# Hybrid attention layer on eight cores: the value projection first, high and low parts of x written in eight pieces with the norm's weight as scale

## The chip, the cores and the metric

The kernel runs on one Trainium2 chip as the same program on its 8 cores, each with its own data. A core has TensorE (matmuls), VectorE, ScalarE, GpSimd and SyncE (SP), which work from separate in-order instruction streams and meet through semaphores, 16 DMA engines, an on-chip memory of 128 partitions, and PSUM, eight banks into which matmuls accumulate. The metric is the device time of the slowest core, in microseconds (us).

## The reference, cut to what matters

```python
def rmsnorm(x, g):
    xf = x.astype(jnp.float32)
    xf = xf * lax.rsqrt(jnp.mean(xf * xf, axis=-1, keepdims=True) + EPS)
    return (xf * g.astype(jnp.float32)).astype(x.dtype)
...
    h = rmsnorm(x, g_mix)
    z = jnp.einsum('btd,dn->btn', h, w_in) + b_in    # q_a k_a v_a q_b k_b v_b forget gates
...
    ya = sink_attention(q, kband, vband, bias, mask, sink)     # sliding window
    yb = fox_attend(qs, kb, vb, cq, c, q_pos, k_pos)           # forgetting attention
    merged = sigmoid(ga) * (ya @ w_oa) + sigmoid(gb) * (yb @ w_ob)
    x = x + merged @ w_out
    h = rmsnorm(x, g_ffn)
    a, u = split(h @ w_gu)
    y = rmsnorm(x + (silu(a) * u) @ w_down, g_final)
```

There are 1,024 prompt rows and 64 sample rows of width 1,024. The change concerns `h = rmsnorm(x, g_mix)` and the projections of values (v_b, with the forget logits) and queries.

## The kernel before

Each core owns 128 prompt rows and 8 sample rows (136 columns, `OWN`) for queries, gates and the feed-forward part, and computes keys and values for all rows itself. x arrives transposed, as eight blocks of 128 features (`KD`), in nine tiles: the core's own prompt rows (x_first, 128 x 8 x 136 with the sample rows), the sample tile (x_smp, 64 columns) and seven tiles of 128 rows (x 0 to x 6). `ORDER` lists them in that order as x = 0 to 8.

Keys and values are computed to full accuracy from halves. A number is split into a high part, rounded to a shorter format (`h_hi`, `w_hi`), and a low part, the rest (`h_lo`, `w_lo`); `three` then issues three matmuls for each product. One **value block** (c, x) is half c of the value columns for tile x, 24 matmuls. It waits for the tile's parts (`h_ready`) and the weight's (`lo_done`). Queries and gates use the plain numbers, in **own blocks** of eight matmuls (16 passes in the trace).

The norm's root is not applied to the halves. They hold x times the weight `g_mix`; the inverse root of a token is multiplied in when VectorE takes a block from PSUM (`values_taken`). The sum of squares of a tile is made by ScalarE (`square`), three adds of VectorE (`summed`), and a small matmul (`statistics`). For the own rows a matmul with ones spreads the sums over all partitions (L596), and `root`, `inverse` and the scaled `h_own` follow.

Preparing a tile x >= 2 goes through four engines. ScalarE squares the raw tile, GpSimd multiplies it in place by `g_mix` (L488), ScalarE rounds it (`high`, L943, one instruction of 1,024 columns), and VectorE subtracts (`low`, L1196, one instruction).

All weights and the seven x tiles come as 512 KB chunks through a ring of five slots, w_raw. SP issues them in the order of the list `CHUNKS`, each after the block, split or tile that held its slot. Before, the list begins: two query chunks, four value chunks (vb 0 to 3, each 128 value columns by 1,024 features), seven x tiles, six query chunks, three gate chunks, then keys. x_first goes through ScalarE's own DMA queue at the start; the forget weights wf_raw go through GpSimd's, after the first chunk has landed.

Every engine's order is written out by hand. TensorE before: query blocks 0 and 1 with the own sums between them, value blocks (0, 0), (0, 1), (1, 0), (1, 1), then (0, x) and (1, x) for x = 2 to 8, queries 2 to 7, three gates, the inverse roots (L626), keys. The first two queries are taken from unscaled `h_own` and multiplied by the inverse root afterwards (`query`, q_tmp).

Of the kernel before, what the change touches and what calls it, by code (L numbers as in the profile page):

```python
# [6 lines left out]
F32 = mybir.dt.float32  # L7
# [6 lines left out]
P = 128  # L14
# [45 lines left out]
Q_FIRST = 2  # L60
QUERY = [("qb", j) for j in range(4)] + [("qa", j) for j in range(4)]
CHUNKS = QUERY[:Q_FIRST] + [("vb", j) for j in range(4)] + [("x", t) for t in range(7)] + QUERY[Q_FIRST:]
# [39 lines left out]
for _j in range(Q_FIRST):  # L102
    DENSE.append((("q", _j), _j, "dve"))
# [4 lines left out]
for _j in range(Q_FIRST, 8):  # L108
    DENSE.append((("q", _j), _j % 3, "act"))
# [97 lines left out]
def build_program():  # L207
# [33 lines left out]
    with ExitStack() as ctx:  # L241
# [74 lines left out]
        q_tmp = place("q_tmp", [P, 4, OWN], at=V0)  # L316
# [66 lines left out]
        tile_scaled, smp_scaled, h_hi_done, h_ready, own_scaled = (new_sem(n) for n in ("tile_scaled", "smp_scaled", "h_hi_done", "h_ready", "own_scaled"))  # L383
        one_filled = new_sem("one_filled")
        k_ready, f_taken, bias_scaled = new_sem("k_ready"), new_sem("f_taken"), new_sem("bias_scaled")
        window_landed, clf_landed = new_sem("window_landed"), new_sem("clf_landed")
        xg_ready, q_taken = new_sem("xg_ready"), new_sem("q_taken")
# [59 lines left out]
        def _(sp):  # L447
            sp.dma_start(par[:, :], par_d).then_inc(par_landed, 16)
            for i in range(N_CHUNKS):
                if SLOT_HELD[i] is not None:  # L450
                    sp.wait_ge(*raw_free(SLOT_HELD[i]))
                elif i >= WIDE_FROM:

                    sp.wait_ge(pe_dense, EVENT[LAST_BEFORE])
# [4 lines left out]
                if i == CH["x", 0]:  # L459
# [14 lines left out]
        def _(g):  # L474
            g.wait_ge(*landed_at(CH["qb", 0]))
            g.dma_start(wf_raw[:, :, :], wf_d.rearrange("p (k h) -> p k h", k=KD)).then_inc(wf_landed, 16)
            g.wait_ge(*landed_at(CH["vb", 1]))
# [5 lines left out]
            for t in range(7):  # L483
                tile = k8(w_raw, RAW_SLOT[CH["x", t]])
                g.wait_ge(squared, t + 3)
                if t == 0:
                    g.wait_ge(par_landed, 16)
                nc.gpsimd.tensor_tensor(tile, tile, par[:, PAR["g_mix"]:PAR["g_mix"] + KD].unsqueeze(2).broadcast_to([P, KD, P]), ALU.mult).then_inc(tile_scaled, 1)  # L488
# [40 lines left out]
        def _(pe):  # L529
# [49 lines left out]
            def value_block(c, x):  # L579
# [6 lines left out]
                for k in range(KD):  # L586
                    last = three(ps[0:w, DENSE[n][1], 0:V_COLS[c][1]], h_hi[:, k, c0:c0 + w], h_lo[:, k, c0:c0 + w], hi[:, k, :], lo[:, k, :], k == 0, k == KD - 1)
# [3 lines left out]
            def query_block(i, ready=None):  # L591
                own_block(GROUP_AT["q", i], CH[QUERY[i]], h_own, ready=ready)
# [22 lines left out]
            for i in range(Q_FIRST, 8):  # L615
                query_block(i)
# [31 lines left out]
            def window_scores(u):  # L648
                b = 2 * u
                if u == 0:  # L650
                    pe.wait_ge(q_taken, Q_FIRST)
# [234 lines left out]
        def _(a):  # L886
            def split_hi(i):
# [6 lines left out]
                nc.scalar.copy(half_of(w_hi, i), k8(w_raw, RAW_SLOT[i])).then_inc(hi_done, 1)  # L894

            def queries(i):
# [3 lines left out]
                if i < Q_FIRST:  # L900
# [804 lines left out]
```

## Time and profile before

| what | core 3, the slowest |
|---|---|
| median of three runs (lowest, highest) | 391.24 us (390.13, 392.52) |
| profiled execution, its own time | 391.21 us |
| span of the profiled execution | 389.6 us |
| spans of the eight cores | 384.1 to 389.6 us |
| busy TensorE, VectorE, ScalarE, GpSimd | 365.8, 164.4, 104.6, 32.2 us |
| first matmul, first value block | 8.21, 18.97 us |
| first query after the values, first key block | 74.57, 97.85 us |

The time of an execution is 1.6 us more than its longest span. A time in brackets behind a row of the timeline is how long the engine stood idle before it, and what ended that. A matmul of plain 32-bit numbers is two passes in the trace, so an own block is 16 rows' worth. PSUM banks, slots and tiles set who may start when; the rows further down show where an engine stood idle.

### The profile page before, as it was taken

The page shows a single profiled execution, that of the slowest core. Times are in us where ns is not written, and L with a number is a line of the kernel's source. Part 1 is how long each engine was busy: PE and PEld are TensorE (multiplying, and loading weights), DVE is VectorE, ACT ScalarE, POOL GpSimd, SP SyncE. Part 2 cuts the span into 40 slices and gives each one's busy share as a digit, 9 for nine tenths or more (in the row PEclk, how much of TensorE's full clock was granted, in tenths as well). Part 3 has the DMA queues.
Part 4 walks back from the last instruction along what each step waited for, and adds up shares of the span by engine and source line. Part 5 has one row for each costly group of instructions (what it writes and reads, how often), then busy time and mean ns, then how long its engine had stood idle before and what let it go on. Part 6 is the DMA issues. An engine that isn't in the chain of part 4 may idle for free.

```text
span 389.6 us, 8230 instructions; the slowest of 8 cores (384.1 to 389.6 us)
## 1 busy us (share of the span) xinstructions
PE 365.8 (94%) x3085; PEld 349.3 (90%) x3085; DVE 164.4 (42%) x346; ACT 104.6 (27%) x223; POOL 32.2 (8%) x45
## 2 busy tenths in 40 slices
PE   1699999997999999999989999999999999999993
PEld 1599999997999999877768889999999999999992
DVE  6499989603317896425461214323222122111113
ACT  3464331136312336435444140113000000110000
POOL 0134250000100000710000000010000000000000
PEclk9989999998999999999999999999999999999997
DMA  7883237075500000799996399999999999998101
GB/s 206 294 216 115 80 101 230 6 243 183 218 0 2 0 3 1 196 342 284 317 343 220 111 262 328 329 344 341 290 325 293 283 291 277 285 286 282 59 2 58
DMA packets 22039, 78.33 MB, mean 201 GB/s; under 512 B 2856, under 2 KB 2984, under 8 KB 21864
## 3 DMA queue, kind: packets, MB, share of 16 engines
q1 hardware_dynamic: 20736, 73.91, 60.6%
q0 software_dynamic: 1120, 3.34, 3.0%
q8 instruction: 26, 0.43, 0.4%
q10 hardware_dynamic: 144, 0.56, 0.4%
q14 instruction: 13, 0.11, 0.1%
HBM read 76.18 MB, written 1.61 MB: 200 GB/s over the span
## 4 chain that ended last, share of the span: by engine, by line
PE 89%; DMA 4%; issue 2%; DVE 2%; ACT 1%; SPq 0%; DVEq 0%; ACTq 0%
PE ps L554 37%; PE ps L879 10%; PE ps L541 10%; PE ps L543 9%; PE ps L542 9%; DMA w_raw<-weights 4%; PE ps L700 2%; PE ps L669 2%; PE ps L728 2%; PE ps L776 1%; PE ps L835 1%; PE ps L722 1%; PE ps L626 1%; PE ps L816 0%; PE ps L657 0%
## 5 line engine op out<-in xcount | busy, mean ns | idle before, releaser
L554 PE MATMUL ps<-h,w_raw 128*128 128x136 f32 x704 | 81.9, 279 | 0.0
L554 PEld LDWEIGHTS ps<-h,w_raw 128*128 128x128 f32 x704 | 81.7, 190 | 0.0
L554 PE MATMUL ps<-h_own,w_raw 128*128 128x136 f32 x384 | 51.5, 294 | 11.0 <-DMA w_raw<-weights 8.2
L554 PEld LDWEIGHTS ps<-h_own,w_raw 128*128 128x128 f32 x384 | 49.2, 203 | 12.5 <-issue 12.3
L541 PE MATMUL ps<-w_hi,h_hi 128*128 128x264 f32 (+3 forms) x144 | 42.2, 293 | 3.4 <-DVE w_lo L1252 3.4
L543 PE MATMUL ps<-w_hi,h_lo 128*128 128x264 f32 (+3 forms) x144 | 41.4, 288 | 0.0
L542 PE MATMUL ps<-w_lo,h_hi 128*128 128x264 f32 (+3 forms) x144 | 41.3, 287 | 0.0
L879 PE MATMUL ps<-act,w_raw 128*128 128x136 f32 x352 | 40.9, 279 | 0.0
L879 PEld LDWEIGHTS ps<-act,w_raw 128*128 128x128 f32 x352 | 40.8, 190 | 0.0
L541 PE MATMUL ps<-h_hi,w_hi 128*128 128x384 f32 (+1 forms) x112 | 36.8, 328 | 0.0
L542 PE MATMUL ps<-h_lo,w_hi 128*128 128x384 f32 (+1 forms) x112 | 36.5, 326 | 0.0
L543 PE MATMUL ps<-h_hi,w_lo 128*128 128x384 f32 (+1 forms) x112 | 36.5, 326 | 0.0
L541 PEld LDWEIGHTS ps<-w_hi,h_hi 128*128 128x128 f32 (+1 forms) x144 | 26.9, 187 | 3.7 <-issue 3.7
L542 PEld LDWEIGHTS ps<-w_lo,h_hi 128*128 128x128 f32 (+1 forms) x144 | 27.0, 187 | 0.0
L543 PEld LDWEIGHTS ps<-w_hi,h_lo 128*128 128x128 f32 (+1 forms) x144 | 26.9, 187 | 0.0
L1152 ACT ACTIVATE silu_a<-silu_in 128x136 f32<-128x136 f32 x22 | 6.9, 316 | 65.3 <-DVE silu_in L1534 65.3
L1175 DVE TENSOR_TENSOR w_lo<-w_raw,w_hi 128x1024 fp32r<-128x1024 f32 x10 | 12.1, 1223 | 24.4 <-ACT w_hi L894 24.4
L541 PEld LDWEIGHTS ps<-h_hi,w_hi 128*128 128x128 f32 x112 | 21.0, 188 | 0.5 <-issue 0.3
L542 PEld LDWEIGHTS ps<-h_lo,w_hi 128*128 128x128 f32 x112 | 21.0, 188 | 0.0
L543 PEld LDWEIGHTS ps<-h_hi,w_lo 128*128 128x128 f32 x112 | 21.0, 188 | 0.0
L1534 DVE TENSOR_TENSOR up<-ps,rms 128x136 f32<-128x136 f32 x22 | 6.6, 299 | 32.5 <-PE ps L554 32.4
L1541 DVE TENSOR_TENSOR x<-ps,x 128x136 f32<-128x136 f32 x8 | 2.4, 300 | 35.1 <-PE ps L879 35.1
(249 smaller groups left out, 460.5 us busy)
## 6 DMA issues: line engine op xcount, KB each, us to landing
w_raw<-weights SPq DMA_DIRECT2D x132, 512.0 KB, 6.5
w_raw<-x_tiles SPq DMA_DIRECT2D x7, 512.0 KB, 4.5
window_bias_sb<-window_bias POOLq DMA_DIRECT2D x1, 1024.0 KB, 5.3
x_first<-x_own ACTq DMA_DIRECT2D x1, 544.0 KB, 4.8
x_own_sb<-x_own POOLq DMA_DIRECT2D x1, 544.0 KB, 11.6
y<-y_sb SPq DMA_DIRECT2D x2, 272.0 KB, 2.2
bv_rows<-b_values POOLq DMA_DIRECT2D x1, 260.0 KB, 6.5
x_smp<-x_sample_rows SPq DMA_DIRECT2D x1, 256.0 KB, 12.0
```

The lines of the kernel that those rows point to most:

```text
L541: nc.tensor.matmul(out, l_hi, r_hi, start=start, stop=False)
L542: nc.tensor.matmul(out, l_hi, r_lo, start=False, stop=False)
L543: return nc.tensor.matmul(out, l_lo, r_hi, start=False, stop=stop)
L554: last = nc.tensor.matmul(ps[:, DENSE[n][1], 0:OWN] if out is None else out, w[:, k, :], x[:, y, 0:OWN], start=y == 0, stop=y == len(kts) - 1)
L626: last = nc.tensor.matmul(ps[:, DENSE[n][1], P * (t % 4):P * (t % 4) + w], inv_tok[0:w, t:t + 1].broadcast_to([w, P]), ident[0:w, 0:w], st ...
L669: nc.tensor.matmul(ps[:, 2 * e + c, :], qb[rows, p, :], k_t[rows, p, cols], start=True, stop=False)
L700: last = nc.tensor.transpose(ps[:, 4 + half, P * x:P * x + P], src, ident)
L728: last = nc.tensor.matmul(ps[rows, PV_BANK[v], 0:P], v_tok[:, kt, dims], src[:, 256 * kt + P * e:256 * kt + P * e + P], start=kt == 0, sto ...
L879: last = nc.tensor.matmul(ps[:, DENSE[n][1], 0:OWN], k8(w_raw, RAW_SLOT[i])[:, t % 8, :], act[:, k, :], start=k == 0, stop=k == NFF - 1)
L1152: nc.scalar.activation(silu_a[:, j % 2, :], silu_in[:, j % 2, :], ACT.Silu).then_inc(silu_ready, 1)
L1175: nc.vector.tensor_tensor(half_of(w_lo, i), k8(w_raw, RAW_SLOT[i]), half_of(w_hi, i).bitcast(F32), ALU.subtract).then_inc(lo_done, 1)
L1534: nc.vector.tensor_tensor(dst[:, j % 2, :], ps[:, DENSE[n][1], 0:OWN], rms[:, 1, :], ALU.mult).then_inc(emptied["dve"], 1)
```

## The change

The values lead. The chunk list now begins with the four value chunks and the seven x tiles, then all eight queries. A value chunk holds 256 columns of four feature blocks instead of 128 columns of eight, so block (0, 0) can begin on vb 0 alone and waits for vb 1 half way. x_first moves to SP's queue, right behind the parameters; wf_raw is issued by GpSimd at once; the bias load `window_bias` no longer follows GpSimd's scalings but the landing of x 3.

ScalarE writes the high parts from raw x, with `g_mix` as the instruction's scale, in eight instructions of 128 columns (64 for the sample tile). VectorE writes the low parts as x times `g_mix` minus the high part, eight instructions too. GpSimd's seven scalings are gone, and a slot that held an x tile is now free when both its parts and its square are done. `h_own`, `b_q` and `inverse` move into the loop over the value tiles. All eight queries use the scaled `h_own`; `query` and q_tmp are gone. TensorE starts with 24 matmuls of ones on ones into a corner of bank 7, whose result nobody reads.

```diff
-CHUNKS = QUERY[:Q_FIRST] + [("vb", j) for j in range(4)] + [("x", t) for t in range(7)] + QUERY[Q_FIRST:]
+CHUNKS = [("vb", j) for j in range(4)] + [("x", t) for t in range(7)] + QUERY
...
             sp.dma_start(par[:, :], par_d).then_inc(par_landed, 16)
+            sp.dma_start(x_first[:, :, :], xown_d.rearrange("p (k n) -> p k n", k=KD)).then_inc(own_landed, 16)
...
                     sp.wait_ge(*raw_free(SLOT_HELD[i]))
+                    if CHUNKS[SLOT_HELD[i]][0] == "x":
+                        sp.wait_ge(squared, CHUNKS[SLOT_HELD[i]][1] + 3)
...
-            g.wait_ge(*landed_at(CH["qb", 0]))
             g.dma_start(wf_raw[:, :, :], wf_d.rearrange("p (k h) -> p k h", k=KD)).then_inc(wf_landed, 16)
...
-            for t in range(7):
-                tile = k8(w_raw, RAW_SLOT[CH["x", t]])
-                g.wait_ge(squared, t + 3)
...
-                nc.gpsimd.tensor_tensor(tile, tile, par[:, PAR["g_mix"]:PAR["g_mix"] + KD].unsqueeze(2).broadcast_to([P, KD, P]), ALU.mult).then_inc(tile_scaled, 1)
...
                 for k in range(KD):
+                    if x == 0 and k % 4 == 0:
+                        parts_ready(CH["vb", 2 * c + k // 4])
...
-            query_block(0, xg_ready)
-            pe.wait_ge(sums_ready, 1)
-            nc.tensor.matmul(ps[:, 3, 0:OWN], ones[:, :], own_sum[:, :], start=True, stop=True).then_inc(own_spread, 1)
-            query_block(1)
-            pe.wait_ge(root_ready, 1)
-            statistics(0)
-
-            parts_ready(CH["vb", 1])
+            pe.wait_ge(ones_filled, 1)
+            for _ in range(24):
+                nc.tensor.matmul(ps[:, 7, 384:512], ones[:, :], ones[:, :], start=True, stop=True)
             pe.wait_ge(wf_ready, 1)
             value_block(0, 0)
+            pe.wait_ge(sums_ready, 1)
+            nc.tensor.matmul(ps[:, 2, 0:OWN], ones[:, :], own_sum[:, :], start=True, stop=True).then_inc(own_spread, 1)
+            value_block(0, 1)
+            statistics(0)
+            value_block(1, 0)
             statistics(1)
-            value_block(0, 1)
-            parts_ready(CH["vb", 3])
-            value_block(1, 0)
             value_block(1, 1)
...
-                nc.scalar.copy(h_hi[:, :, c0:c0 + w], src).then_inc(h_hi_done, 1)
+                for k in range(KD):
+                    nc.scalar.activation(h_hi[:, k, c0:c0 + w], src[:, k, 0:w], ACT.Copy, scale=par[:, PAR["g_mix"] + k:PAR["g_mix"] + k + 1]).then_inc(h_hi_done, 1)
...
-                v.wait_ge(h_hi_done, x + 1)
-                nc.vector.tensor_tensor(h_lo[:, :, c0:c0 + w], src, h_hi[:, :, c0:c0 + w].bitcast(F32), ALU.subtract).then_inc(h_ready, 1)
+                for k in range(KD):
+                    v.wait_ge(h_hi_done, KD * x + k + 1)
+                    last = nc.vector.scalar_tensor_tensor(out=h_lo[:, k, c0:c0 + w], in0=src[:, k, 0:w], scalar=par[:, PAR["g_mix"] + k:PAR["g_mix"] + k + 1],
+                                                          in1=h_hi[:, k, c0:c0 + w].bitcast(F32), op0=ALU.mult, op1=ALU.subtract)
+                last.then_inc(h_ready, 1)
...
+                if x == 2:
+                    for k in range(KD):
+                        nc.vector.tensor_scalar(h_own[:, k, :], x_first[:, k, :], par[:, PAR["g_mix"] + k:PAR["g_mix"] + k + 1], None, ALU.mult).then_inc(xg_ready, 1)
...
+                    nc.vector.reciprocal(inverse[:, :], root[:, :]).then_inc(inverted, 1)
+                if x == 3:
...
+                    nc.vector.tensor_tensor(h_own[:, :, :], h_own[:, :, :], inverse[:, :].unsqueeze(1).broadcast_to([P, KD, OWN]), ALU.mult).then_inc(own_scaled, 1)
```

ScalarE (ACT) at the program's start, before. A row has the line, the operation, out<-in by the program's names, the size, and the semaphores it waits for (landed0 to landed4 are the slots of the ring).

```order
L960 DMA x_first<-x_own 128x1088
L962 ACTIVATE root_tok<-one 128x1 [waits one_filled]
L922 ACTIVATE sq<-x_first 128x1088 [waits own_landed]
L943 CAST h_hi<-h_own 128x8x128 [waits xg_ready]
L894 CAST w_hi<-w_raw 128x8x128 [waits landed2]
L968 ACTIVATE root<-ps,eps 128x136 [waits own_spread,dve_fill]
L894 CAST w_hi<-w_raw 128x8x128 [waits landed3]
L971 CAST w_hi<-wf_raw 128x8x8 [waits wf_landed]
L949 ACTIVATE root_tok<-ps,eps 128x1 [waits stat_done]
```

ScalarE at the program's start, now.

```order
L953 ACTIVATE root_tok<-one 128x1 [waits one_filled]
L955 CAST w_hi<-wf_raw 128x8x8 [waits wf_landed]
L935 ACTIVATE h_hi<-x_first,par 128x128 [waits par_landed,own_landed]
L935 ACTIVATE h_hi<-x_first,par 128x128 x7
L887 CAST w_hi<-w_raw 128x4x256 [waits landed0]
L887 CAST w_hi<-w_raw 128x4x256 [waits landed1]
L935 ACTIVATE h_hi<-x_smp,par 128x64 [waits smp_landed]
L935 ACTIVATE h_hi<-x_smp,par 128x64 x7
L911 ACTIVATE sq<-x_first 128x1088 [waits own_landed]
L914 ACTIVATE sq<-x_smp 128x512 [waits smp_landed]
```

The forget weights' cast now stands first, and the square of x_first has moved from the front to behind the sample tile's eight pieces.

VectorE (DVE) from the own rows on, before.

```order
L1241 TENSOR_SCALAR h_own<-x_first,par 128x136 [waits par_landed,own_landed]
L1241 TENSOR_SCALAR h_own<-x_first,par 128x136 x7
L1182 TENSOR_TENSOR sq<-sq 128x544 [waits squared]
L1184 TENSOR_TENSOR sq<-sq 128x272 [waits dve_step]
L1189 TENSOR_TENSOR own_sum<-sq 128x136 [waits dve_step]
L1196 TENSOR_TENSOR h_lo<-h_own,h_hi 128x8x128 [waits h_hi_done]
L1244 TENSOR_SCALAR b_q<-par 128x8
L1175 TENSOR_TENSOR w_lo<-w_raw,w_hi 128x8x128 [waits hi_done]
L1247 RECIPROCAL inverse<-root 128x136 [waits root_ready]
L1210 TENSOR_TENSOR q_tmp<-ps,inverse 128x136 [waits inverted,pe_dense]
L1175 TENSOR_TENSOR w_lo<-w_raw,w_hi 128x8x128 [waits hi_done]
L1252 TENSOR_TENSOR w_lo<-wf_raw,w_hi 128x8x8 [waits wf_hi_done]
```

VectorE from the own rows on, now.

```order
L1185 SCALAR_TENSOR_TENSOR h_lo<-x_first,par,h_hi 128x128 [waits par_landed,own_landed,h_hi_done]
L1185 SCALAR_TENSOR_TENSOR h_lo<-x_first,par,h_hi 128x128 [waits h_hi_done] x7
L1225 TENSOR_TENSOR w_lo<-wf_raw,w_hi 128x8x8 [waits wf_hi_done]
L1163 TENSOR_TENSOR w_lo<-w_raw,w_hi 128x4x256 [waits hi_done] x2
L1185 SCALAR_TENSOR_TENSOR h_lo<-x_smp,par,h_hi 128x64 [waits h_hi_done] x8
L1170 TENSOR_TENSOR sq<-sq 128x544 [waits squared]
L1172 TENSOR_TENSOR sq<-sq 128x272 [waits dve_step]
L1177 TENSOR_TENSOR own_sum<-sq 128x136 [waits dve_step]
```

Low parts and splits now come first, the own sums behind the sample tile's low parts, and the reciprocal and the query product have left this place.

ScalarE where the queries end and the key weights' casts (w_hi) begin, before.

```order
L906 ACTIVATE qa<-ps,b_q 128x128 [waits pe_dense]
L911 ACTIVATE qa_s<-ps,b_q 64x8 x2
L894 CAST w_hi<-w_raw 128x1024 [waits pe_dense,landed2]
L906 ACTIVATE qa<-ps,b_q 128x128 [waits pe_dense]
L911 ACTIVATE qa_s<-ps,b_q 64x8 x2
L894 CAST w_hi<-w_raw 128x1024 [waits pe_dense,landed3]
L916 ACTIVATE gates<-ps,par 128x136 [waits pe_dense]
```

The same place, now.

```order
L895 ACTIVATE qa<-ps,b_q 128x128 [waits pe_dense]
L900 ACTIVATE qa_s<-ps,b_q 64x8 x2
L905 ACTIVATE gates<-ps,par 128x136 [waits pe_dense]
L887 CAST w_hi<-w_raw 128x1024 [waits pe_dense,landed2]
L905 ACTIVATE gates<-ps,par 128x136 [waits pe_dense]
L887 CAST w_hi<-w_raw 128x1024 [waits pe_dense,landed3]
```

The cast of ka (landed2) no longer stands ahead of the last query but behind it and behind the first gate.

## Rows read from the trace of the kernel before

**Rows 1.** Cores: span and mean granted TensorE clock.

```profile
core 3: 389.6 us, clock 0.986
...
core 7: 384.1 us, clock 0.997
```

**Rows 2.** Chain of waits of core 7: start us, us, what.

```profile
90.85 2.15 PE ps L626 x18
```

**Rows 3.** Timeline, core 3, TensorE, queries on: start us, us, instructions, [idle before].

```profile
74.57 14.99 PE L554 MATMUL ps<-h_own,w_raw 128*128 128x136 f32 x128
92.24 3.53 PE L554 MATMUL ps<-h_own,w_raw 128*128 128x136 f32 x16 [2.69 <-ACT qa_s L911]
95.61 2.31 PE L626 MATMUL ps<-consts_sb,inv_tok 128*128 128x128 f32 x18
```

**Rows 4.** Timeline, core 3, TensorE, program start and value blocks.

```profile
8.21 3.96 PE L554 MATMUL ps<-h_own,w_raw 128*128 128x136 f32 x16 [8.21 <-DMA w_raw<-weights]
...
18.97 0.36 PE L541 MATMUL ps<-w_hi,h_hi 128*128 128x264 f32 x1 [3.38 <-DVE w_lo L1252]
...
32.63 0.36 PE L541 MATMUL ps<-w_hi,h_hi 128*128 128x264 f32 x1
```

**Rows 5.** Chain of waits of core 3, among the queries.

```profile
84.07 5.98 DMA w_raw<-weights
```

**Rows 6.** Windows: stretch, sum, busy PE PEld DVE ACT POOL, PEclk, DMA, GB/s.

```profile
93.00:94.00 1.00, 1.00 (x7) 1.00 (x6) 0.67 (x1) 0.97 (x3) 0.00 (x0) 0.50 0.81 299
```

**Rows 7.** DMA issues: what, queue, count, KB each, us to landing.

```profile
x_first<-x_own ACTq DMA_DIRECT2D x1, 544.0 KB, 4.8
...
par<-params SPq DMA_DIRECT2D x1, 32.0 KB, 2.8
wf_raw<-w_forget POOLq DMA_DIRECT2D x1, 32.0 KB, 6.8
```

**Rows 8.** Timeline, core 3, ScalarE, program start.

```profile
5.92 1.11 ACT L922 ACTIVATE sq<-x_first 128x1088 f32<-128x1088 f32 x1 [2.86 <-DMA x_first<-x_own]
...
13.66 1.04 ACT L894 CAST w_hi<-w_raw 128x1024 fp32r<-128x1024 f32 x1 [4.90 <-DMA w_raw<-weights]
...
17.52 0.40 ACT L906 ACTIVATE qb<-q_tmp,b_q 128x128 f32<-128x128 f32 x1 [1.26 <-DVE q_tmp L1210]
17.82 0.59 ACT L911 ACTIVATE qb_s<-q_tmp,b_q 64x8 f32<-64x8 f32 x2
```

**Rows 9.** Timeline, core 3, VectorE, start and value blocks.

```profile
2.27 2.67 DVE L1236 MEMSET negc<- 104x3136 f32 x1 [0.60 <-issue]
5.94 1.69 DVE L1241 TENSOR_SCALAR h_own<-x_first,par 128x136 f32<-128x136 f32 x8 [0.99 <-DMA x_first<-x_own]
...
15.95 1.00 DVE L1247 RECIPROCAL inverse<-root 128x136 f32<-128x136 f32 x1
...
22.34 1.28 DVE L1259 TENSOR_TENSOR h_own<-h_own,inverse 128x1088 f32<-128x1088 f32 x1
...
25.96 2.31 DVE L1182 TENSOR_TENSOR sq<-sq 128x512 f32<-128x512 f32 x1
...
31.90 0.48 DVE L1222 SCALAR_TENSOR_TENSOR v_tok<-ps,inv_tok,bv_rows 128x256 f32<-128x256 f32 x1
...
59.55 1.22 DVE L1291 TENSOR_SCALAR running<-running 8x2048 f32<-8x2048 f32 x1
60.79 0.69 DVE L1182 TENSOR_TENSOR sq<-sq 128x512 f32<-128x512 f32 x1
...
62.19 0.29 DVE L1189 TENSOR_TENSOR tile_sum<-sq 128x128 f32<-128x128 f32 x1 [0.17 <-DVE sq L1184]
62.40 1.22 DVE L1196 TENSOR_TENSOR h_lo<-w_raw,h_hi 128x1024 fp32r<-128x1024 f32 x1
...
64.01 0.92 DVE L1222 SCALAR_TENSOR_TENSOR v_tok<-ps,inv_tok,bv_rows 128x256 f32<-128x256 f32 x2
```

**Rows 10.** Weight chunks requested from 60 to 100 us (SP, L456).

```profile
DMA to landing us min/median/max: 3.6/5.9/9.5
```

More of the change, by code:

```diff
@@ L107 @@
 LAST_VALUES = DENSE[-1][0]
-for _j in range(Q_FIRST, 8):
+for _j in range(8):
     DENSE.append((("q", _j), _j % 3, "act"))
@@ L614, in _ @@
             pe.wait_ge(own_scaled, 1)
-            for i in range(Q_FIRST, 8):
-                query_block(i)
+            for i in range(8):
+                own_block(GROUP_AT["q", i], CH[QUERY[i]], h_own)
             for j in GATES_TURNOVER:
@@ L650, in window_scores @@
                 if u == 0:
-                    pe.wait_ge(q_taken, Q_FIRST)
                     pe.wait_ge(emptied["act"], EMPTIED[GROUP_AT["q", 7]][1])
@@ L993, in _ @@
                 token_root(x)
-            for i in range(2, 7):
+            a.wait_ge(bias_scaled, 1)
+            for i in range(8):
                 queries(i)
+            gate(GATES_TURNOVER[0])
             split_hi(CH["ka", 0])
-            queries(7)
+            gate(GATES_TURNOVER[1])
             split_hi(CH["va", 0])
-            gate(GATES_TURNOVER[0])
+            gate(GATES_TURNOVER[2])
             split_hi(CH["kb", 0])
-            gate(GATES_TURNOVER[1])
-            gate(GATES_TURNOVER[2])
             a.wait_ge(exp_in, 1)
@@ L1239, in _ @@
             v.wait_ge(own_landed, 16)
-            for k in range(KD):
-                nc.vector.tensor_scalar(h_own[:, k, :], x_first[:, k, :], par[:, PAR["g_mix"] + k:PAR["g_mix"] + k + 1], None, ALU.mult).then_inc(xg_ready, 1)
-            summed(0)
             low(0)
-            nc.vector.tensor_scalar(b_q[:, :], par[:, PAR["b_q"]:PAR["b_q"] + 8], SCALE, None, ALU.mult).then_inc(bias_scaled, 1)
-            split_lo(CH["vb", 0])
-            v.wait_ge(root_ready, 1)
-            nc.vector.reciprocal(inverse[:, :], root[:, :]).then_inc(inverted, 1)
-            v.wait_ge(inverted, 1)
-            query(0)
-            split_lo(CH["vb", 1])
             v.wait_ge(wf_hi_done, 1)
             nc.vector.tensor_tensor(v_part(w_lo, 0)[:, :, 2 * P:2 * P + HEADS], wf_raw[:, :, :], v_part(w_hi, 0)[:, :, 2 * P:2 * P + HEADS].bitcast(F32), ALU.subtract).then_inc(wf_ready, 1)
-            token_inverse(0)
+            split_lo(CH["vb", 0])
+            split_lo(CH["vb", 1])
+            low(1)
+            summed(0)
             summed(1)
-            nc.vector.tensor_tensor(x_smp[:, :, :], x_smp[:, :, :], par[:, PAR["g_mix"]:PAR["g_mix"] + KD].unsqueeze(2).broadcast_to([P, KD, DEC]), ALU.mult).then_inc(smp_scaled, 1)
-            query(1)
-            low(1)
-            v.wait_ge(emptied["dve"], EMPTIED[GROUP_AT["q", 1]][1])
-            nc.vector.tensor_tensor(h_own[:, :, :], h_own[:, :, :], inverse[:, :].unsqueeze(1).broadcast_to([P, KD, OWN]), ALU.mult).then_inc(own_scaled, 1)
             split_lo(CH["vb", 2])
             split_lo(CH["vb", 3])
-            token_inverse(1)
-            v.wait_ge(q_taken, Q_FIRST)
+            token_inverse(0)
             v.wait_ge(bv_landed, 16)
@@ L1589, in weight_stream @@
     for j in range(4):
-        s[CH["vb", j]] = tiles(w_in, VB + P * j)
+        columns = w_in[512 * (j % 2):512 * (j % 2) + 512, VB + 256 * (j // 2):VB + 256 * (j // 2) + 256]
+        s[CH["vb", j]] = columns.reshape(4, P, 256).transpose(1, 0, 2).reshape(P, 8, P)
     for j in range(NFF):
```

104 lines of the change are left out of this document (47 added, 57 removed).

## The prediction

> **What bounds the kernel now.** I read the spans of the cores first. Core 3 is the last with 389.6 us, core 7 the first with 384.1 [rows 1]. The profiled execution took 391.21 us, which is the median of the three runs (391.24), so I work from it and add 1.6 us to core 3's span.
>
> Then I read, in the chain of waits and in TensorE's timeline, where a core starts the key blocks, which come right behind the small matmuls of L626. Core 7 ends those at 90.85 + 2.15 = 93.0 and has 291.1 us left [rows 2]; core 3 ends them at 97.9 and has 291.7 left [rows 3]. The tails are equal within 0.6 us while the fronts differ by 4.9. So **what the front gains reaches the end**, and only the front has to be forecast.
>
> The front has three parts on TensorE of core 3. (a) Until 32.63: it waits 8.21 us for the first weight chunk, does two query blocks, waits 3.38 us for VectorE's low parts, starts the first value block at 18.97, and has block (0, 2) at 32.63 [rows 4]. (b) From 32.63 to 74.57, fourteen value blocks, 41.94 us, 3.0 each. (c) From 74.57 to 97.92, six query and three gate blocks and L626. Eight blocks take 14.99 us (1.87 each); then TensorE idles 2.69 us for ScalarE's seventh query, and the ninth block takes 3.53 us [rows 3]. The chain shows why: that query stood behind a cast whose chunk was 5.98 us on its way [rows 5].
>
> That idle is paid twice. Behind it the granted clock is 0.50, the 1.2 GHz level [rows 6], and the ninth block runs 3.53 instead of 1.87, 1.7 us more.
>
> **Part (a), worked forward.** Gone from TensorE's start are two query blocks, from the path to the values also the root and its reciprocal. What now decides is loads, ScalarE's eight pieces, and VectorE.
>
> Loads. SP's queue now carries par, x_first, vb 0, vb 1, x_smp, vb 2, vb 3. The old first chunk landed at 8.21, with x_first and par on the way beside it (1,088 KB); the old vb 0, at 2,112 KB, landed at 13.66 [rows 4, 7, 8]. x_first landed 4.8 us after its issue [rows 7], at 5.9; I keep 5.9, with 8.2 as its bound. vb 0 now ends at the same 1,088 KB: 8.2. Between 8.2 and 13.66 by bytes, vb 1 (1,600 KB) lands near 10.9, x_smp (1,856 KB) near 12.3; I take 10.4 and 12.0, with 10.9 and 13.66 as the bounds of x_smp. GpSimd's wf load is now the first thing that ScalarE waits for, with all its front behind it. It took 6.8 us under a full queue, par 2.8 under an empty one [rows 7]; issued at about 1.1 that is 3.9 to 7.9. Little is queued ahead of it then, so I take it ahead of x_first.
>
> ScalarE. A 128-column piece with a per-partition operand takes 0.40 and the next starts 0.30 later; two narrow ones take 0.59 [rows 8]. High parts of the first tile: 8 x 0.30 = 2.4 us, 5.9 to 8.3. The bounds are one cast of the same tile, 1.04, and 8 x 0.40. Cast of vb 0: 8.3 to 9.3.
>
> VectorE. A 128-column two-input instruction takes 0.29, and the next starts 0.21 later [rows 9], so the eight low pieces run in ScalarE's shadow. Low part of vb 0: 1.22, 9.4 to 10.7. **First value matmul at 10.7 instead of 18.97.** vb 1 is cast by 11.4 and low by 12.6, so block (0, 0) ends near 14.1.
>
> Then a new wait. The matmul that spreads the own sums stands between blocks (0, 0) and (0, 1) and waits for the sums; all of TensorE is queued behind it. ScalarE reaches the squares only after the pieces of the sample tile: 12.0 + 8 x 0.25 = 14.0, and the square of 1.11 [rows 8] ends at 15.1. VectorE's three adds take 62.40 - 60.79 = 1.6 [rows 9]: 16.8. TensorE idles about 2.7 us, as much as the idle behind which the clock was 0.50. I therefore count one slow stretch (+1.7). The spreading ends at 17.3, block (0, 1) at 20.3 or, slow, 22.0. Meanwhile VectorE does the sample sums and the low parts of vb 2 and vb 3 by about 20.6, so (1, 0) and (1, 1) follow at once: 25.0 and 28.1. The low pieces of the next tile are ready near 24. Block (0, 2) starts at 28.1 instead of 32.63: **-4.5 us**.
>
> The 24 warm-up matmuls (48 passes) run from 1.4 on. Even if all go at the early rate of 3.96 / 16 = 0.25 us [rows 4] they end at 13.3, block (0, 0) at 16.3, still before 16.8. They cost nothing under the cover of the wait for the sums.
>
> **Part (b).** GpSimd's scaling goes. Beside it VectorE's first add took 2.31 instead of 0.69 [rows 9], but TensorE did not wait for that here. Of a tile's 6.0 us ScalarE needs 2.4 for pieces, 1.1 for the square and a short root. VectorE needs 4.14 now (60.79 to 64.93), 1.22 of it the low part [rows 9]; with eight pieces at 0.21 it is 2.9 + 1.7 = 4.6. Beside that come the own scaling (1.69), the reciprocal (1.0) and the product (1.28), moved here, and one pass of 1.22 that was here [rows 9]. Five tiles: 5 x 4.6 + 5.2 = 28.2 against 29.9 on TensorE. It fits with little to spare: 0. If that cover goes, each 0.1 us per piece costs 4 us.
>
> **Part (c).** Eleven own blocks instead of nine: 11 x 1.87 = 20.6, and 2.1 for L626, 22.7 against 23.35: **-0.7 us**. The two extra blocks (3.7 us) are paid by the idle (2.69) and the slow block (1.7), because all eight queries now stand before the cast of ka. For that the chunks must keep up. A chunk is requested when the block that held its slot ends and is needed four blocks later, 7.4 us; the median landing of this stretch is 5.9 [rows 10]. SP's added wait for a tile's square ends a microsecond after its high pieces, and the loads behind it have a tile of slack. The 1 MB bias load comes some 30 us earlier and meets tiles that are needed 10 us later. Both 0.
>
> **Sum.** 391.2 - 4.5 - 0.7 = **386.0 us**.
>
> **Rivals.** 1. The clock stays at 2.4 GHz across the new gap: -1.7, **384.3**. For it: the gap may be shorter than 2.7. Against it: the fall after 2.69 [rows 3, 6].
>
> 2. A load of the start is late. x_smp at 13.66 moves the sums by 1.7; wf at 7.9 starts the pieces 2.2 later, of which x_smp's own lateness hides most. About +1.8: **387.8**. For it: the places of the loads are estimates from bytes alone. VectorE fills a large tile from 2.27 to 4.94 [rows 9], just when GpSimd issues wf. The Trainium skill, "SBUF — State Buffer", section "SBUF: two separate sides", says that a load issued by GpSimd cannot get its descriptors written while VectorE holds the port pair that the two share. By that rule wf would be the late one; no run so far has the two together.
>
> 3. VectorE's eight pieces do not overlap: 0.29 each, 2.3 a tile, 5 x 5.2 + 5.2 = 31.3 against 29.9: +1.4, **387.4**. For it: each piece waits for a high piece of its own. Against it: the 0.21 of [rows 9]. The Trainium skill, "VectorE: DVE Perf Modes", section on the TRN2 errata, speaks against such a cut: many small tiles pay a fixed cost each, and it advises 512 elements or more. The trace agrees on the fixed cost, 0.29 for 128 columns against 1.22 for 1,024 [rows 9].
>
> 4. **VectorE becomes the bound (slower).** The widest scalar-tensor-tensor row, 256 columns from PSUM, takes 0.48 [rows 9]. If a piece costs that, a tile takes 2.9 + 3.8 = 6.8, five take 33.8 + 5.2 = 39.0, 9.1 over TensorE: **395.1**. It begins to cost at 0.25 us per piece, has eaten the gain at 0.38 and is slower by 0.5% from 0.43 on. Against it: 128 of those columns a piece does not have.
>
> 5. The chunks do not keep up in part (c). The worst landing of that stretch is 9.5 us [rows 10], 2.1 beyond the 7.4; with a slow block behind it +3.8: **389.8**, no measurable change. For it: eleven blocks in a row drain a ring of five.
>
> 6. The change does not do what it says: the lead is lost to a wait behind the key blocks, **391**. Against it: the equal tails [rows 1, 2, 3].
>
> **How the numbers follow.** Chances: forecast 0.48, rival 1 0.12, rival 2 0.15, rival 3 0.07, rival 4 0.06, rival 5 0.07, rival 6 0.05. A measurement of this kernel can tell some 0.5%, 2 us, from no change. Faster by that (below 389.3) are the forecast and rivals 1 to 3, 0.82; within it rivals 5 and 6, 0.12; slower rival 4, 0.06. The range takes in rivals 1 to 3. Low end: rival 1 with x_smp at 10.9 (-1.1), 383.2. High end: rivals 2 and 3 together, 389.2.
>
> **What would show it.** Right: first value matmul near 10.7, an idle near 3 us before the spreading matmul and a granted clock of 0.50 behind it, block (0, 2) near 28, queries from about 70, eleven blocks without a gap, L626 ended near 92.7, ScalarE's pieces 0.30 apart and VectorE's 0.21. Wrong: gaps between value blocks put down to VectorE, a gap among the queries put down to a DMA, or tails other than 291 to 292 us.

## The result, and the profile after

The changed kernel takes 385.73 us (median of four runs, 385.6 to 386.31), the kernel before, run beside it, 391.71 (390.13 to 392.52). The ratio is 0.9855, with a 95% interval of 0.9821 to 0.989: faster by 1.1 to 1.8%. Forecast were 386.0 us and a range of 383.2 to 389.2. Some executions of every kernel run slower, with one half of the chip at a lower clock; the medians and ratios given here and below leave them out.

The profiled execution took 385.64 us. Its slowest core and the one that was slowest before ([rows 1]):

```profile
core 1: 384.1 us, clock 0.990
...
core 3: 382.3 us, clock 0.991
```

The eight cores now lie within 1.8 us of each other; before it was 5.5. TensorE's timeline on core 1 (start, duration, what it does, and in brackets the idle ahead of it with what ended that), which answers to [rows 3, 4]:

```profile
12.33 0.36 PE L539 MATMUL ps<-w_hi,h_hi 128*128 128x264 f32 x1 [2.41 <-DVE w_lo L1163]
...
17.44 0.57 PE L597 MATMUL ps<-own_sum,ones 128*128 128x136 f32 x2 [1.97 <-DVE own_sum L1177]
...
28.41 0.28 PE L539 MATMUL ps<-w_hi,h_hi 128*128 128x264 f32 x1
```

The first value block starts at 12.33 instead of 18.97 on the slowest core before, block (0, 2) at 28.41 instead of 32.63, and on core 1 the idle of 2 us ahead of the spreading matmul is there. Behind it the granted clock falls, as these windows of core 1 show (start:end, length, busy us and count of PE, PEld, DVE, ACT, POOL, then granted clock, DMA share, GB/s):

```profile
18.00:20.00 2.00, 2.00 (x11) 2.00 (x10) 1.90 (x4) 2.00 (x8) 0.00 (x0) 0.50 0.73 237
20.00:22.00 2.00, 2.00 (x14) 2.00 (x14) 0.63 (x1) 0.12 (x1) 0.00 (x0) 0.73 0.79 259
22.00:24.00 2.00, 2.00 (x19) 2.00 (x18) 0.90 (x4) 1.25 (x2) 0.00 (x0) 1.00 0.75 223
```

Core 1 is the only one of the eight on which this happened. On the seven others the idle ahead of the spreading matmul is 1.13 us or less, and the granted clock is at 0.50 in the first value block instead, behind an idle of 3.0 to 5.2 us ahead of it. Core 0, the second slowest (383.9 us), is the clearest:

```profile
13.77 0.56 PE L539 MATMUL ps<-w_hi,h_hi 128*128 128x264 f32 x1 [5.21 <-DVE w_lo L1163]
...
18.76 0.40 PE L597 MATMUL ps<-own_sum,ones 128*128 128x136 f32 x2
```

Its block (0, 2) starts at 28.11. On all cores it starts between 26.88 and 28.41.

From 30 to 70 us TensorE has no idle at all on core 1, although VectorE needs more for its low parts than I had reckoned. ScalarE's start and one tile of VectorE on core 1, each from the timeline of its engine:

```profile
7.33 0.24 ACT L955 CAST w_hi<-wf_raw 128x64 fp32r<-128x64 f32 x1 [4.57 <-DMA wf_raw<-w_forget]
7.48 2.44 ACT L935 ACTIVATE h_hi<-x_first,par 128x128 fp32r<-128x128 f32 x8
9.84 1.03 ACT L887 CAST w_hi<-w_raw 128x1024 fp32r<-128x1024 f32 x1
...
12.09 2.02 ACT L935 ACTIVATE h_hi<-x_smp,par 128x64 fp32r<-128x64 f32 x8
14.01 1.09 ACT L911 ACTIVATE sq<-x_first 128x1088 f32<-128x1088 f32 x1
```

```profile
57.57 2.19 DVE L1185 SCALAR_TENSOR_TENSOR h_lo<-w_raw,par,h_hi 128x128 fp32r<-128x128 f32 x8
59.68 0.68 DVE L1170 TENSOR_TENSOR sq<-sq 128x512 f32<-128x512 f32 x1
60.46 0.43 DVE L1172 TENSOR_TENSOR sq<-sq 128x256 f32<-128x256 f32 x1
```

ScalarE's eight pieces take 2.44, VectorE's 2.19, and the first add is back at 0.68; it had been 2.31 beside GpSimd's scaling [rows 9]. Behind the values stand eleven own blocks without a gap, from 70.26 on. L620, the old L626, ends at 92.96 on core 1, and 291.1 us are left.

### The profile page after: what moved, and what is told of

Same layout as the page of the kernel before. It is cut to its first block, busy times and chain, and to the rows that moved or that the text cites. A ratio compares the mean times of both kernels' runs of the same rounds, so it can differ in the third digit from the quotient of the medians.

```text
span 384.1 us, 8495 instructions; the slowest of 8 cores (382.3 to 384.1 us)
## 1 busy us (share of the span) xinstructions
PE 369.4 (96%) x3133; PEld 353.5 (92%) x3133; DVE 162.5 (42%) x406; ACT 116.4 (30%) x286; POOL 18.3 (5%) x38
## 4 chain that ended last, share of the span: by engine, by line
PE 91%; DMA 2%; DVE 2%; ACT 2%; issue 1%; SPq 0%; DVEq 0%; ACTq 0%
PE ps L552 40%; PE ps L872 11%; PE ps L539 10%; PE ps L541 9%; PE ps L540 9%; DMA w_raw<-weights 2%; PE ps L693 2%; PE ps L662 2%; PE ps L721 2%; PE ps L769 1%; PE ps L828 1%; PE ps L715 1%; PE ps L620 1%; PE ps L809 1%; PE ps L650 1%
## 5 line engine op out<-in xcount | busy, mean ns | idle before, releaser
L552 PE MATMUL ps<-h_own,w_raw 128*128 128x136 f32 x384 | 47.1, 281 | 0.1
L552 PEld LDWEIGHTS ps<-h_own,w_raw 128*128 128x128 f32 x384 | 45.3, 190 | 1.4 <-issue 1.2
L539 PE MATMUL ps<-w_hi,h_hi 128*128 128x264 f32 (+3 forms) x144 | 42.3, 294 | 2.4 <-DVE w_lo L1163 2.4
L935 ACT ACTIVATE h_hi<-w_raw,par 128x128 fp32r<-128x128 f32 x56 | 17.1, 392 | 0.0
```

The costliest lines, as they stand in the source:

```text
L539: nc.tensor.matmul(out, l_hi, r_hi, start=start, stop=False)
L552: last = nc.tensor.matmul(ps[:, DENSE[n][1], 0:OWN] if out is None else out, w[:, k, :], x[:, y, 0:OWN], start=y == 0, stop=y == len(kts) - 1)
L935: nc.scalar.activation(h_hi[:, k, c0:c0 + w], src[:, k, 0:w], ACT.Copy, scale=par[:, PAR["g_mix"] + k:PAR["g_mix"] + k + 1]).then_inc(h_hi ...
```

## The experiments

Three sets of four kernels were run, each set on one chip together with the kernel before. One thing must be known to read them. The granted clock of the dense stretches was 1.00 in the second set, as in the runs above, and fell to 0.81 for long parts of them in the first and the third (on core 0 of e1 from 80 to 95 us and, with breaks, from 234 on), where the kernel before took 416.5 and 413.0 us instead of 391.3. So times are compared within a set only, as a ratio to the kernel before of that set.

### Set 1: one part undone or done alone

**e1**, the kernel before with ScalarE's new order behind the value blocks, and nothing else:

```diff
-            for i in range(2, 7):
+            for i in range(2, 8):
                 queries(i)
-            split_hi(CH["ka", 0])
-            queries(7)
-            split_hi(CH["va", 0])
             gate(GATES_TURNOVER[0])
-            split_hi(CH["kb", 0])
+            split_hi(CH["ka", 0])
             gate(GATES_TURNOVER[1])
+            split_hi(CH["va", 0])
             gate(GATES_TURNOVER[2])
+            split_hi(CH["kb", 0])
```

> The kernel before, with one edit: ScalarE takes all its queries ahead of the cast of ka, as the changed kernel does; nothing leads, two query blocks still stand at the front. Theory A (the gain is mostly this order): the idle of 2.69 us ahead of the ninth block and the 1.7 us of the slow ninth block go, the first key block starts near 93.5 instead of 97.9 on the slowest core, and the time falls by about 4 us to 387, that is by two thirds or more of what the whole change gave (6.0 us). Theory B (the gain is the lead of the values): the idle moves to the next wait on the same chunk, the time stays within 1 us of the kernel before.

**e2**, the changed kernel with the old order there (the diff above turned round, for eight queries):

> The changed kernel with ScalarE's old order behind the value blocks: seven queries, cast of ka, the eighth query, cast of va, then gates and kb. Theory A (the order is most of the gain): the idle ahead of the last blocks and the slow block behind it come back, +4 us, about 390. Theory B (the lead is the gain): the chunk of ka is requested earlier relative to the queries now that there are eight of them in a row, the cast waits for nothing, and the time stays within 0.5 us of 385.7.

**e3**, the changed kernel with the spreading matmul one block later:

```diff
             value_block(0, 0)
+            value_block(0, 1)
             pe.wait_ge(sums_ready, 1)
             nc.tensor.matmul(ps[:, 2, 0:OWN], ones[:, :], own_sum[:, :], start=True, stop=True).then_inc(own_spread, 1)
-            value_block(0, 1)
             statistics(0)
```

> The changed kernel with the spreading matmul moved one value block back: (0, 0), (0, 1), then the wait for the own sums. Theory A (the wait for the sums costs its 2 us of idle and a slow clock stretch, and the front reaches the end): no idle over 1 us between block (0, 0) and block (1, 0), no granted clock near 0.50 there, block (0, 2) near 25.6 instead of 28.4, the time about 2.8 us less, near 382.9. Theory B (VectorE is late next: its low parts of the third and fourth value chunk end at 19.4 and 20.6): the idle only moves ahead of block (1, 0), the clock falls there, the gain is at most 1 us. Theory C (the value stage is bound by VectorE, so that a lead is eaten there): block (0, 2) comes early, but gaps put down to VectorE's low parts show in the value stage and the queries start no earlier than 70.

**e4**, the changed kernel without the warm-up:

```diff
-            for _ in range(24):
-                nc.tensor.matmul(ps[:, 7, 384:512], ones[:, :], ones[:, :], start=True, stop=True)
```

> The changed kernel without the 24 matmuls of ones on ones at the start. Theory A (as forecast: they cost nothing and, since the wait for the sums brings the clock down anyway, give nothing): within 0.5 us of 385.7. Theory B (they pay: without them the first value block starts at the slow early rate, 0.22 instead of 0.12 us apart): block (0, 0) ends 2 to 3 us later; the wait for the sums at 17.4 hides some of that, +0.5 to +1.5 us. Theory C (they cost, since their end stands ahead of the first value block on some core): up to 0.8 us faster.

Measured, as ratios to the kernel before: e1 0.9983 (0.9968 to 0.9998), e2 1.0013 (0.9997 to 1.0029), e3 0.9991 (0.9972 to 1.0011), e4 1.0001 (0.9979 to 1.0024). No edit moved the time by more than 0.2%, and the three that carry the lead of the values gained nothing by it. The windows of e3, core 3 (PE busy, granted clock, DMA share, GB/s), say where it went:

```profile
30.00:40.00 10.00, 10.00 (x82) 0.91 0.69 262
80.00:90.00 10.00, 10.00 (x74) 0.81 0.77 249
...
250.00:260.00 10.00, 10.00 (x74) 0.81 1.00 345
```

TensorE is busy throughout, at less clock: the value blocks, which nothing interrupts now, get 0.91 between 30 and 40 us, the eleven own blocks 0.81 (23.12 us instead of 20.55). On e1, whose value blocks still have gaps of 0.6 to 1.8 us at the start, core 3 had 1.00 from 30 to 40, and its nine blocks took 18.78 instead of 16.84. The small matmuls ahead of the key blocks end at 96.9 on core 3 of e3 and at 95.3 on core 3 of e1. So a front without idle loses its lead there to the clock. The Trainium skill, "TensorE: Matmul & The Clock Gate", section "Seeing it yourself", note on the peak-current limiter, names 13/16 of the full clock, which is 0.81, as the level at which a die is held by such a limit when three or more of its cores run dense matmuls. The rows of this set agree on the level, 0.81; those of the next set, with eight cores at the same work, show 1.00. What sets the two apart is not shown.

That the whole change is worth nothing on such a chip is likely from e2, e3 and e4, each one edit away from it, but the changed kernel itself was not run there.

### Set 2: the same at a granted clock of 1.00

The changed kernel (c0) and the first three of set 1 once more:

> The changed kernel itself, as the yardstick for the runs beside it, and to tell how far its gain holds where the granted clock falls in the dense stretches (0.81 in the queries and in the feed-forward part of the runs above, which took 416 us with every edit). Theory A (the front's gain reaches the end, whatever the clock): 1.4 to 1.6% less than the kernel before, either way. Theory B (where the clock falls to 0.81 in dense stretches, a front without idle loses it there again): 1.5% less at a granted clock of 1.00 in the feed-forward part, within 0.3% of the kernel before at 0.81.

> The kernel before with ScalarE's eight queries ahead of the cast of ka, once more. Above, the nine blocks ran without an idle (18.8 us in a row, granted clock 0.82 between 80 and 90 us), so the edit does what it should; whether the time follows was covered by the clock. Theory A (most of the gain is this order): at a granted clock of 1.00 the key blocks start 4 us earlier and the time is 387 to 388, 1% under the kernel before. Theory B (it is the lead): 390 to 391. At 0.81 both give 416.

> The changed kernel with ScalarE's old order behind the value blocks, once more. Above, the idle ahead of the last block was 0 to 1.2 us by core instead of 2.7, though the blocks ran at 0.81 and gave the chunk more time. Theory A (the order is most of the gain): idle of 1.5 to 2.7 us ahead of the tenth or eleventh block, a slow block behind it, +3 to +4 us over the changed kernel. Theory B (with the lead the chunk comes in time): within 1 us of the changed kernel.

> The changed kernel with the spreading matmul one value block later, once more. Above, the idle of 2 us was gone on all cores, and block (0, 2) began near 26, but the granted clock fell to 0.82 to 0.90 in the value stage between 30 and 50 us and gave the lead back. Theory A (the lead reaches the end where the clock stays): -2.5 us against the changed kernel, at a granted clock of 1.00 from 26 us on. Theory B (VectorE is late next): gaps in the value stage put down to VectorE, within 1 us of the changed kernel.

| kernel | median us | ratio to before (95%) | L620 ends (L626 in c1), first to last core |
|---|---|---|---|
| c0, changed | 385.41 | 0.9864 (0.9828 to 0.9901) | 90.8 to 93.2 |
| c1, new order alone | 387.42 | 0.9904 (0.9868 to 0.9939) | 90.8 to 93.3 |
| c2, lead, old order | 389.35 | 0.9953 (0.9928 to 0.9977) | 93.3 to 95.8 |
| c3, spreading later | 385.49 | 0.9849 (0.9816 to 0.9883) | 90.3 to 93.1 |

**Two thirds of the gain are ScalarE's order behind the values**, theory A of c1 and c2: that order alone gives 1.0%, the rest without it 0.5%, and together they are 1.4 to 1.5%. The intervals are wide for a share (0.6 to 1.3% and 0.2 to 0.7%), but both runs put the larger part with the order. c2 is 3.9 us over c0 by medians, as theory A had it; the profiled execution, one of the fastest of c2, accounts for 2.7 of that (longest span 386.7 to 384.0), and what the others add stays open. On its core 3, TensorE's last block and what ScalarE waited for:

```profile
91.60 2.09 PE L552 MATMUL ps<-h_own,w_raw 128*128 128x136 f32 x16 [1.71 <-ACT qa_s L900]
```

```profile
89.48 1.05 ACT L887 CAST w_hi<-w_raw 128x1024 fp32r<-128x1024 f32 x1 [4.58 <-DMA w_raw<-weights]
90.55 0.37 ACT L895 ACTIVATE qa<-ps,b_q 128x128 f32<-128x128 f32 x1
90.82 0.53 ACT L900 ACTIVATE qa_s<-ps,b_q 64x8 f32<-64x8 f32 x2
```

This is the chain of [rows 5]: a query behind a cast whose chunk is on its way. Here the clock stayed at 1.00 behind the idle; on core 5, with 2.57 us of it, it fell to 0.56 (mean of 90 to 92 us). The kernel before shows both, too. Its core 3 fell to 0.50 behind 2.69 us [rows 3, 6]; its cores 0, 6 and 7 kept 1.00, core 0 behind a longer idle:

```profile
91.76 2.09 PE L554 MATMUL ps<-h_own,w_raw 128*128 128x136 f32 x16 [2.74 <-ACT qa_s L911]
```

So "paid twice" holds for the slowest core and four others, and the length of the idle alone does not tell. In c1 the nine blocks run in one piece:

```profile
L554 PE MATMUL ps<-h_own,w_raw x144: 279/279/279, 74.0 to 90.6; 128*128 128x136 f32 x144
```

(144 matmuls on core 6, the shortest, the median and the longest all 279 ns.)

**c3 went against its theory A.** The idle ahead of the spreading matmul is gone on all eight cores, the time is the same. No gap of theory B or C appeared either. The slow stretch lies on the other side, in the first value block. Core 3 of c3, first value matmul and windows:

```profile
13.53 0.56 PE L539 MATMUL ps<-w_hi,h_hi 128*128 128x264 f32 x1 [4.12 <-DVE w_lo L1163]
```

```profile
14.00:16.00 2.00, 2.00 (x11) 0.50 1.02 282
16.00:18.00 2.00, 2.00 (x16) 0.85 1.01 104
```

TensorE had ended its warm-up 4.1 us earlier, and the first value block runs at 0.50, the 1.2 GHz level. So it is on all eight cores of c3 (idle 3.07 to 4.27), from the first matmul or at most 1.2 us behind it. But c0 had it there already on six cores of eight (idle 2.65 to 4.96). Only its core 3 (idle 1.88) has a fast first block and the slow stretch behind the wait for the sums; core 4 (idles of 2.58 and 1.58) has no slow stretch at all. Theory A had been read from one core: only cores 3 and 4 of c0 wait for the sums by more than 0.7 us. The latest block (0, 2) of the eight cores starts at 28.60 in c0 and at 28.55 in c3. The idle that was left, ahead of the first value block, led to the next two kernels.

### Set 3: the idle ahead of the first value block, and VectorE's margin

**e5** packs the front and **e6** adds ten warm-up matmuls to it (TensorE's order; ScalarE and VectorE follow as the expectation says):

```diff
             value_block(0, 0)
+            value_block(0, 1)
+            value_block(1, 0)
             pe.wait_ge(sums_ready, 1)
...
-            value_block(0, 1)
             statistics(0)
-            value_block(1, 0)
-            statistics(1)
             value_block(1, 1)
+            statistics(1)
```

```diff
-            for _ in range(24):
+            for _ in range(34):
```

> The changed kernel with the front packed: ScalarE takes the high parts of the first tile ahead of the cast of wf and the third and fourth value chunk ahead of the squares, VectorE follows (low parts of the next tile ahead of the inverse), and the spreading matmul stands behind block (1, 0). Moving that matmul alone took its idle of 2 us away, but the first value block, behind an idle of 4 us, then ran at a granted clock of 0.50, and the time stayed. Theory A (the places of wf and of the squares were the rest): first value matmul 0.3 to 1.2 us earlier, no idle between blocks, block (0, 2) near 25.5, -2 us, 383.4. Theory B (what decides is the idle between the warm-up and the first value matmul, 2 to 4 us, behind which the first blocks run slow): the lead of up to 2.6 us is lost there, within 0.7 us of the changed kernel.

> The kernel above with 34 instead of 24 warm-up matmuls, so that they end near 11.8 instead of 9.9 us. Theory A (the warm-up is of no use, as forecast): the same as the kernel above within 0.5 us. Theory B (the idle ahead of the first value matmul brings the clock down): that idle is under 1.5 us, the first value block runs at a granted clock of 1.00 on all cores, 1 to 2.5 us less than the kernel above, near 382.

e5 came to 0.9976 (0.9958 to 0.9995), e6 to 0.9942 (0.9923 to 0.9962), both at 0.81 in dense stretches. In e5 six cores of eight have a slow first value block, as its theory B says; that it stays within 0.7 us of the changed kernel cannot be told, as that kernel was not in this set. Core 3 of e5, then of e6 (first value matmul; windows):

```profile
12.83 0.36 PE L539 MATMUL ps<-w_hi,h_hi 128*128 128x264 f32 x1 [3.26 <-DVE w_lo L1163]
```

```profile
14.00:16.00 2.00, 2.00 (x11) 0.50 1.00 318
16.00:18.00 2.00, 2.00 (x15) 0.77 0.99 343
```

```profile
12.24 0.36 PE L539 MATMUL ps<-w_hi,h_hi 128*128 128x264 f32 x1 [1.06 <-DVE w_lo L1163]
```

```profile
14.00:16.00 2.00, 2.00 (x17) 1.00 1.00 260
16.00:18.00 2.00, 2.00 (x19) 1.00 0.93 323
```

With the idle at 1 us the first block runs at 1.00. So it was on seven cores of e6 (idle under 2 us); core 4, where the loads came late (first value matmul at 14.40, idle 2.33), had 0.52, and was the slowest. Block (0, 2) starts at 24.9 to 25.9 on those seven, at 25.1 to 28.0 in e5, and 1.3 us of time follow. Theory B of e6 holds on these seven, and its gain is at the lower end of what was expected. e6 also shows that a better front is not always lost at 0.81: 0.6% are left of it. Whether e6 beats the changed kernel at a granted clock of 1.00 was not tried.

**e7** cuts the low parts of the seven later tiles in sixteen, **e8** keeps GpSimd busy:

```diff
                 for k in range(KD):
                     v.wait_ge(h_hi_done, KD * x + k + 1)
-                    last = nc.vector.scalar_tensor_tensor(out=h_lo[:, k, c0:c0 + w], ...
+                    for d in range(0, w, w // n):
+                        last = nc.vector.scalar_tensor_tensor(out=h_lo[:, k, c0 + d:c0 + d + w // n], ...
```

```diff
+            for t in range(7):
+                g.wait_ge(squared, t + 3)
...
+                for tile, k in ((qa, 0), (qb, 4)):
+                    nc.gpsimd.tensor_tensor(tile[:, :, :], x_first[:, k:k + 4, 0:P], ...
```

> The changed kernel with VectorE's low parts of the seven later tiles in sixteen pieces of 64 columns instead of eight of 128; nothing else moves. A piece of 64 columns took 0.20 us (1.65 for the eight of the sample tile), so a tile costs 3.3 instead of 2.2, five tiles in the value stage 5.5 us more. VectorE is idle for 3.1 of the 40 us from 30 to 70. Theory A (the margin is thin, as the forecast's sum has it: the stage is near VectorE's bound): +2.4 to +5.5 us over the changed kernel, gaps between value blocks put down to VectorE's low parts. Theory B (part of VectorE's work in that stage is not due there, the blocks have more slack than the sum shows): within 0.5 us of the changed kernel.

> The changed kernel with GpSimd busy again in the value stage: for each of the seven later tiles, at the point where it used to scale it, it multiplies the own tile by the norm's weight into two tiles that nobody reads (two instructions of 128 by 512, as many elements as the scaling had). Theory A (that GpSimd is silent makes room for the sixteen pieces of ScalarE and VectorE): VectorE's first add takes 2.3 instead of 0.7 us again, five tiles 8 us, of which VectorE's idle covers 3.1; +3 to +5 us over the changed kernel. Theory B (the stall is covered as it was before the change): the add takes 2.3 us, TensorE does not wait, within 0.5 us of the changed kernel.

e7: 1.0119 (1.0097 to 1.0141). e8: 1.0202 (1.0175 to 1.0229). The changed kernel was not in this set; e5, with the same low parts, is at 0.9976, so by medians e7 is 5.9 us and e8 8.9 us over it, or 4.9 and 7.9 over the kernel before, which the lead kernels of set 1 equalled. Neither yardstick is the right one: the front of e5 is better than that of e7 (block (0, 2) at 25.1 to 28.0 against 27.1 to 28.7). VectorE and TensorE on core 0 of e7 (the second row groups the value matmuls from 30 to 70 us: busy, mean ns, idle ahead of them):

```profile
55.18 3.22 DVE L1187 SCALAR_TENSOR_TENSOR h_lo<-w_raw,par,h_hi 128x64 fp32r<-128x64 f32 x16
```

```profile
L539 PE MATMUL ps<-w_hi,h_hi 128*128 128x256 f32 (+1 forms) x92 | 27.5, 299 | 3.6 <-DVE v_tok L1207 3.4 <-issue 0.2
```

A tile's low parts cost 1.03 us more, and queries start at 74.8 to 76.4 (e5: 67.5 to 70.3). The value blocks now wait for VectorE: theory A. The instruction they wait for is v_tok, which empties a PSUM bank and stands behind the low parts in VectorE's order. On core 0 the stage from block (0, 2) to the queries takes 47.7 us, in e5 42.3. Of the 5.4 between them 3.6 are idle; behind the longest idle, 2.33 us, the clock is at 0.50 from 48.4 to 51.8, which is about 1.7 us more by an estimate from these rows (half of 3.4). Core 0 of e8, VectorE and GpSimd:

```profile
47.45 2.09 DVE L1195 SCALAR_TENSOR_TENSOR h_lo<-w_raw,par,h_hi 128x128 fp32r<-128x128 f32 x8
...
53.50 3.75 DVE L1195 SCALAR_TENSOR_TENSOR h_lo<-w_raw,par,h_hi 128x128 fp32r<-128x128 f32 x8
57.17 0.68 DVE L1180 TENSOR_TENSOR sq<-sq 128x512 f32<-128x512 f32 x1
```

```profile
52.48 2.00 POOL L497 TENSOR_TENSOR qa<-x_first,par 128x512 f32<-128x512 f32 x1 [7.03 <-ACT sq L928]
54.45 1.08 POOL L497 TENSOR_TENSOR qb<-x_first,par 128x512 f32<-128x512 f32 x1
```

Here the expectation had the place wrong: the add keeps its 0.68, and the low pieces are held, 3.75 us for eight, with 2.09 a tile earlier while GpSimd was idle. The sign is theory A's, the price higher: 7.9 to 8.9 us for 3 to 5. Part of it is a burst: GpSimd stands behind the bias load, starts at 28.1 and does three tiles' worth in a row until 34.9, and the eight pieces that fall into that take 7.12 us (28.15 to 35.27). Part is the clock again, at 0.50 from 51.6 to 58.4 on core 0. With GpSimd busy like this the eight pieces cost more than the whole change gains; a scaling spread as in the kernel before was not tried with them.

## Why the prediction was right, and where it was not

**The bound and the tails.** Right. The tails are 291.1 on core 1 and 290.8 to 291.2 on all cores, so the front's gain reached the end. It did so at a granted clock of 1.00; in set 1 it did not.

**The loads.** This is the step that failed. wf was taken to land ahead of x_first, at 3.9 to 7.9, and x_first at 5.9. On core 1 wf released ScalarE at 7.3, x_first took 5.4 us from its issue at 1.5, and the pieces began at 7.48 instead of 5.9. The first value matmul came at 12.33 instead of 10.7, and at 12.10 to 13.77 on the eight cores. The 4.8 us for x_first was core 3's; on the eight cores of the kernel before it took 4.0 to 6.7, now 5.2 to 6.8. Half of rival 2 had come true (wf). The Trainium skill's rule that stood there ("SBUF — State Buffer", "SBUF: two separate sides") says that a load issued by GpSimd cannot get its descriptors written while VectorE holds the port pair that they share. These runs do not show it at work: wf took 5.4 to 7.1 us here, beside VectorE's fill, and 5.8 to 7.2 in the kernel before, long after it. In c0 x_first, issued by SP, took 4.9 to 7.1 us, and wf 5.1 to 7.3 on the same cores. Both were late alike.

**On core 1 the wait for the sums hid most of that.** Block (0, 0) ended at 15.5 instead of 14.1, the sums came at 17.44 instead of 16.8. The idle was 1.97, not 2.7, the slow stretch behind it came as forecast, and block (0, 2) started at 28.41 for 28.1: 0.3 us off. That is one core. On the seven others the cause of the slow stretch was another: the idle ahead of the first value block, 3.0 to 5.2 us there, which the working does not count as a cost of the clock. One slow stretch was forecast and one came, for a reason that was not in the sum. That core 0, with late loads and no wait for the sums, reached block (0, 2) at 28.11 is luck as far as the forecast goes. Core 3, from whose rows the forecast was made, reached it at 26.88 and ended at 382.3, some 2 us ahead of what was forecast for it. And c3 shows that taking away the later wait is not enough. Rival 1 was set aside with one core's fall; cores 0, 6 and 7 of the kernel before, and core 4 of c0, speak for it.

**The warm-up.** "They cost nothing" is right: they end at 8.4 to 9.9, ahead of every first value matmul. They also give nothing: without them (e4) block (0, 2) starts at 27.2 to 28.1, with them (e2, the same chip) at 27.0 to 28.6. The likely reason, that they end too early, was not in the working. Ten more are worth something behind the packed front (e6); on the changed kernel that was not tried.

**The pieces.** ScalarE's 0.30 apart: right (2.44 for eight). VectorE's were forecast at 0.21 and came at 0.27 (2.18 for eight): between the forecast and rival 3. By rival 3's sum that would have cost 5 x 5.1 + 5.2 = 30.7 against 29.9, some 0.8 us; TensorE had no idle, so the sum was that much too high. Its slope came out near: e7 adds 0.13 us per piece, by "each 0.1 us costs 4 us" 5.2, and 4.9 to 5.9 were measured. But only 3.6 us of that are TensorE's wait; the rest is mostly a slow clock behind it, which the slope does not contain.

**Part (c).** Right to the tenth: 70.26 to 92.96 is 22.7 us. No chunk came late in the profiled execution; in c3, core 5 waited 0.5 us for one.

**Sum.** 386.0 against 385.64 for the profiled execution: the front 0.3 later, part (b) 41.85 for 41.94, the tail 0.6 shorter than core 3's, and part (c) as forecast. These are core 1's numbers, now the slowest, against a sum made for core 3.

**By cause it reads otherwise than by stage.** The working books -4.5 under the lead and -0.7 under part (c). But the lead contains two query blocks (3.7 us) that only moved from (a) to (c). By cause its own numbers are -4.4 for ScalarE's order (2.69 + 1.7) and -0.8 for the lead; set 2 measured 1.0% (some 3.8 us) and 0.5% (some 1.8 us). The order was treated as the payment for the two blocks, and is most of the gain.

## What to carry to other kernels

When a change moves work from one stage to another, sum by cause beside the sum by stage: an edit of a few lines gave here two thirds of what the large one gave, at a granted clock of 1.00. Waits behind which the clock falls have to be looked for all along the start and on every core: the wait that the forecast named was the cause on one core of eight, the one that it left out on the other seven. And a front that is won by leaving no idle is worth measuring on a chip whose clock gives way under load, because there it may be worth little (e6) or nothing (e2 to e4).

## What was not expected of the hardware

The granted clock of the same program under the same load was 1.00 between 250 and 260 us in set 2 and 0.81 in set 1, and every edit of the front in set 1 vanished in the difference. GpSimd and VectorE hold each other, and not evenly: in e8 eight scalar-tensor-tensor pieces took 2.09 us alone, 3.75 beside two GpSimd instructions and 7.12 beside six in a row, while these six kept their 1.04 to 1.18. GpSimd's instruction took 2.00 where it started 0.18 us into a VectorE product of 1.28 us (L1276, 52.30 to 53.58). Which of VectorE's instructions is held depends on where the two meet: the add before the change [rows 9], the low pieces in e8.
